# The mixer's step first in each place on TensorE, queries in quarters, keys and routing six places later, three query blocks kept

## What was changed

In every tick TensorE now runs the mixer's stage (`ahead.until`) before the pieces of the feed-forward. `index_rows` goes from tick 0 to tick 5, `weight_rows` and the last `add_rows` of a block from 2 to 3, the other three `add_rows` from 6, 10, 14 to 7, 11, 15. The queries, two pieces of eight products each in ticks 3 and 4, become four pieces in ticks 6 to 9, and the scores go from 5 to 10. ScalarE's and VectorE's pieces follow: `best_keys` from ticks 6 to 10 into 11 to 15, `route` from 11 to 15 into ticks 0 to 4 of the next block. The second query block of heads 5, 6 and 7 is loaded once, in tile 1, into memory that the later projection has left, and is used again in tiles 2 and 3, so six loads fall away. The waits of the shared bank are set anew for this order.

```diff
-    g_row = Space(K.sb, S0, mem.at).take(D)
+    over_S = Space(K.sb, S0, mem.at)
+    g_row, wq_kept = over_S.take(D), over_S.take(3, DC + 1, P)
...
+    KEPT = [(5, 1), (6, 1), (7, 1)]
...
+    def kept_at(n, s):
+        return KEPT.index((n % NH, s)) if n >= NH and (n % NH, s) in KEPT else None
+    def wq_loads(n, s):
+        return sum(kept_at(i, s) is None for i in range(n + 1))
...
                 for s in range(2):
-                    if n:
-                        sp.wait_ge(s_out, n)
-                    sp.dma_start(wq[:, s, :, :]...).then_inc(wq_in[s], 16)
+                    j = kept_at(n, s)
+                    if j is None:
+                        if n:
+                            sp.wait_ge(s_out, n)
+                        sp.dma_start(wq[:, s, :, :]...).then_inc(wq_in[s], 16)
+                    elif t == 1:
+                        sp.dma_start(wq_kept[:, j, :, :]...).then_inc(wq_kept_in[j], 16)
...
-            def queries(n, s):
+            def queries(n, s, half):
...
-                    if n > 2:
-                        pe.wait_ge(wT_kept, n - 2)
...
-                for c in range(DC):
+                for c in range(4 * half, 4 * half + 4):
...
             def index_rows(n):
...
+                if n > 1:
+                    pe.wait_ge(wT_kept, n - 1)
...
             def weight_rows(n):
                 G.await_(pe, "by_row", n)
-                pe.wait_ge(idxT_kept, min(n + 3, N))
+                pe.wait_ge(idxT_kept, min(n + 2, N))
+                if n + 2 < N:
+                    pe.wait_ge(s_kept, n + 3)
...
                 for tick in range(16):
-                    if tick == (0 if n else 2) and n + 1 < N:
-                        index_rows(n + 1)
-                    if tick == 2:
+                    ahead.until(n, tick)
+                    if tick == 3:
                         if 2 <= n:
                             add_rows(n - 2, 3)
                         if 1 <= n <= N:
                             weight_rows(n - 1)
-                    if tick in (3, 4) and n + 2 < N:
-                        queries(n + 2, tick - 3)
-                    if tick == 5 and n + 2 < N:
+                    if tick == 5 and n + 1 < N:
+                        index_rows(n + 1)
+                    if 6 <= tick < 10 and n + 2 < N:
+                        queries(n + 2, (tick - 6) // 2, tick % 2)
+                    if tick == 10 and n + 2 < N:
                         scores(n + 2)
-                    if tick in (6, 10, 14) and 1 <= n <= N:
-                        add_rows(n - 1, (tick - 6) // 4)
-                    ahead.until(n, tick)
+                    if tick in (7, 11, 15) and 1 <= n <= N:
+                        add_rows(n - 1, (tick - 7) // 4)
                     later_half.until(n, tick)
...
# ScalarE
-                    if tick == 2 and n == 0:
-                        exps(1)
+                    if tick == 3 and n + 1 < N:
+                        exps(n + 1)
-                    if tick in (3, 4) and 1 <= n <= N:
+                    if tick in (4, 5) and 1 <= n <= N:
                         ...
-                    if tick == 5 and n + 2 < N:
+                    if tick == 10 and n + 2 < N:
                         keep_queries(n + 2)
-                    if tick == 6 and n + 2 < N:
+                    if tick == 11 and n + 2 < N:
                         keep_scores(n + 2)
-                    if tick == 14 and n + 2 < N:
-                        exps(n + 2)
...
# VectorE
-                    if tick == (1 if n else 2) and n + 1 < N:
+                    if tick < 5 and 1 <= n < N - 1:
+                        route(n + 1, tick)
+                    if tick == 5 and n + 1 < N:
                         keep_rows(n + 1)
-                    if 6 <= tick < 11 and n + 2 < N:
-                        best_keys(n + 2, tick - 6)
                     if tick >= 11 and n + 2 < N:
-                        route(n + 2, tick - 11)
+                        best_keys(n + 2, tick - 11)
```

More of the change, by code:

```diff
@@ L244, in flow @@
     wq_in = [sem("wq_in0"), sem("wq_in1")]
+    KEPT = [(5, 1), (6, 1), (7, 1)]
+    wq_kept_in = [sem(f"wq_kept_in{j}") for j in range(len(KEPT))]
     tables = sem("tables")
@@ L410, in _ @@
                 for s in range(2):
-                    if n:
-                        sp.wait_ge(s_out, n)
-                    sp.dma_start(wq[:, s, :, :].rearrange("p c n -> p (c n)"),
-                                 K.wq_sk[2 * h + s]).then_inc(wq_in[s], 16)
+                    j = kept_at(n, s)
+                    if j is None:
+                        if n:
+                            sp.wait_ge(s_out, n)
+                        sp.dma_start(wq[:, s, :, :].rearrange("p c n -> p (c n)"),
+                                     K.wq_sk[2 * h + s]).then_inc(wq_in[s], 16)
+                    elif t == 1:
+                        sp.dma_start(wq_kept[:, j, :, :].rearrange("p c n -> p (c n)"),
+                                     K.wq_sk[2 * h + s]).then_inc(wq_kept_in[j], 16)
                 if h == 3 and t:
@@ L953, in before, with wq_of @@
                 yield from mixed(t)
-            def queries(n, s):
+            def wq_of(n, s):
+                j = kept_at(n, s)
+                return wq[:, s, :, :] if j is None else wq_kept[:, j, :, :]
+            def queries(n, s, half):
                 t = n // NH
-                if s == 0:
+                if s == 0 and half == 0:
                     Am.await_(pe, "h2T1", t)
@@ L962, in queries @@
                         pe.wait_ge(idxT_kept, n)
-                    if n > 2:
-                        pe.wait_ge(wT_kept, n - 2)
-                pe.wait_ge(wq_in[s], 16 * n + 16)
-                for c in range(DC):
-                    mm = pe.matmul(ps[:, 4, s * P:(s + 1) * P], wq[:, s, c, :], h2T[:, c, :],
+                j = kept_at(n, s)
+                if j is None:
+                    pe.wait_ge(wq_in[s], 16 * wq_loads(n, s))
+                else:
+                    pe.wait_ge(wq_kept_in[j], 16)
+                for c in range(4 * half, 4 * half + 4):
+                    mm = pe.matmul(ps[:, 4, s * P:(s + 1) * P], wq_of(n, s)[:, c, :], h2T[:, c, :],
                                    start=(c == 0), stop=(c == DC - 1))
-                if s == 1:
+                if s == 1 and half == 1:
                     mm.then_inc(q_out, 1)
@@ L974, in scores @@
                 for s in range(2):
-                    mm = pe.matmul(ps[:, 4, (2 + s) * P:(3 + s) * P], q_sb[:, s, :], wq[:, s, DC, :],
+                    mm = pe.matmul(ps[:, 4, (2 + s) * P:(3 + s) * P], q_sb[:, s, :], wq_of(n, s)[:, DC, :],
                                    start=True, stop=True)
@@ L1023, in _ @@
                 for s in range(2):
-                    queries(n, s)
+                    queries(n, s, 0)
+                    queries(n, s, 1)
                 scores(n)
@@ L1426, in _ @@
                     later_half.until(n, tick - 1)
-                    if tick == 2 and n == 0:
-                        exps(1)
                     if tick == 1 and 1 <= n <= N:
                         tanh(n - 1)
-                    if tick == 3 and n > NH and n % NH == 1:
-                        finish(n // NH - 1, 0)
-                    if tick in (3, 4) and 1 <= n <= N:
-                        if tick == 3:
+                    if tick == 3 and n + 1 < N:
+                        exps(n + 1)
+                    if tick in (4, 5) and 1 <= n <= N:
+                        if tick == 4:
                             keep_weights(n - 1)
-                        blocks(n - 1, tick - 3)
-                    if tick == 5 and n + 2 < N:
+                        blocks(n - 1, tick - 4)
+                    if tick in (5, 9) and n > NH and n % NH == 1:
+                        finish(n // NH - 1, (tick - 5) // 4)
+                    if tick == 10 and n + 2 < N:
                         keep_queries(n + 2)
-                    if tick == 6 and n + 2 < N:
+                    if tick == 11 and n + 2 < N:
                         keep_scores(n + 2)
-                    if tick == 7 and n > NH and n % NH == 1:
-                        finish(n // NH - 1, 1)
-                    if tick == 14 and n + 2 < N:
-                        exps(n + 2)
                     ahead.until(n, tick)
@@ L1910, in _ @@
                             (best_keys, route)[tick](1, part)
-                    if tick == (1 if n else 2) and n + 1 < N:
+                    if tick < 5 and 1 <= n < N - 1:
+                        route(n + 1, tick)
+                    if tick == 5 and n + 1 < N:
                         keep_rows(n + 1)
-                    if tick in (5, 9) and n > NH and n % NH == 1:
-                        finish(n // NH - 1, (tick - 5) // 4)
-                    if 6 <= tick < 11 and n + 2 < N:
-                        best_keys(n + 2, tick - 6)
+                    if tick in (7, 11) and n > NH and n % NH == 1:
```

(3 more changed lines are left out.)

## The program it belongs to

```python
def peer_ffn(h, w_q, sub_keys, u, v):                 # 8 heads, 16 experts each, 16384 experts
    q = (h @ w_q).reshape(b, t_len, H, 2, PEER_D_QUERY // 2)
    s = jnp.einsum('bthcd,hckd->bthck', q, sub_keys)
    s_top, i_top = lax.top_k(s, K)                    # best 16 keys of each half
    cand = (s_top[..., 0, :, None] + s_top[..., 1, None, :]).reshape(b, t_len, H, K * K)
    best, j = lax.top_k(cand, K)                      # best 16 pairs
    experts = i1 * nk + i2
    gates = jax.nn.softmax(best, axis=-1)
    ...
        act = jax.nn.gelu(jnp.einsum('cd,ckd->ck', xc, u[ec]))      # rows of u gathered
        return jnp.einsum('ck,ckd->cd', act * gc, v[ec])            # rows of v gathered

x = x + concat(y_nsa, y_rwkv) @ w_out                 # the mixer, needed before peer_ffn
x = x + peer_ffn(rms_norm(x, norm_ffn_g), ...)
out = rms_norm(x, norm_final_g)
```

## Where the time went without the edit

| | before |
|---|---|
| time, median of 3 runs | 1855.12 us (1848.63 to 1857.94) |
| time of the profiled execution | 1853.95 us |
| its span | 1852.2 us |
| TensorE matmuls busy | 1278.0 us (69%) |
| VectorE busy | 1144.5 us (62%) |
| GpSimd busy | 987.6 us (53%) |
| ScalarE busy | 486.2 us (26%) |
| DMA | 635.33 MB, of them 536.94 MB by the gathers |

### Its profile

How to read it: one execution, slowest core, us unless ns; L and a number is a source line. 1 busy time by engine, 2 the same in 40 slices (tenths; PEclk the granted TensorE clock), 3 DMA queues, 4 the chain that set the end, 5 groups by cost and what they waited for, 6 DMA issues and landing times.

```text
span 1852.2 us, 22134 instructions
## 1 busy us (share of the span) xinstructions
PE 1278.0 (69%) x7318; PEld 794.6 (43%) x7318; DVE 1144.5 (62%) x3184; ACT 486.2 (26%) x1554; POOL 987.6 (53%) x1075
## 2 busy tenths in 40 slices
PE   6999876876898687758866787588754444444333
PEld 5888644554674454436632344266322112212000
DVE  3334327666765668488766775877666666666650
ACT  1134412443112335422122454331121111111001
POOL 3000003564534567567656666666567666666773
PEclk9999876897988888779876797798877776666667
DMA  5430238899989999999999999999999999999996
GB/s 210 137 117 1 101 113 297 314 411 336 351 301 381 391 391 409 392 380 409 380 413 409 409 409 409 368 380 385 413 409 409 409 409 390 409 409 409 405 409 237
DMA packets 176000, 635.33 MB, mean 343 GB/s; under 512 B 20240, under 2 KB 26384, under 8 KB 174480
## 3 DMA queue, kind: packets, MB, share of 16 engines
q0 software_dynamic: 147456, 536.94, 74.1%
q1 hardware_dynamic: 18560, 79.73, 11.4%
q10 hardware_dynamic: 9872, 17.26, 2.6%
HBM read 626.11 MB, written 5.64 MB: 341 GB/s over the span
## 4 chain that ended last, share of the span: by engine, by line
PE 42%; DMA 21%; DVE 17%; POOL 9%; issue 7%; ACT 3%; ACTq 0%; SPq 0%; POOLq 0%; DVEq 0%
DMA sb<-in_peer_v,sb 13%; PE ps L1012 8%; DVE sb L1834 8%; DMA sb<-in_peer_u,sb 7%; PE ps L967 6%; PE ps L717 5%; POOL sb L514 4%; PE ps L556 4%; POOL sb L503 4%; PE ps L599 4%; PE ps L625 2%; PE ps L930 2%; PE ps L654 1%; PE ps L709 1%; PE ps L975 1%
## 5 line engine op out<-in xcount | busy, mean ns | idle before, releaser
L503 POOL DMA_INDIRECT sb<-in_peer_u,sb x512 | 486.3, 950 | 459.2 <-DVE sb L1819 252.8
L1834 DVE CUSTOM_DVE_ANT_0 sb<-sb,ps 128x1024 f32<-128x1024 f32 x512 | 619.8, 1214 | 165.6 <-DMA sb<-in_peer_u,sb 164.4
L514 POOL DMA_INDIRECT sb<-in_peer_v,sb x512 | 485.7, 949 | 385.9 <-PE ps L1012 238.4
L1012 PE MATMUL ps<-sb 128*32 128x512 f32 x2048 | 355.8, 827 | 353.7 <-DMA sb<-in_peer_v,sb 353.7
L1012 PEld LDWEIGHTS ps<-sb 128*32 128x32 f32 x2048 | 72.6, 135 | 539.8 <-issue 536.4
L967 PE MATMUL ps<-sb 128*128 128x128 f32 x1024 | 158.4, 323 | 26.4 <-ACT sb L1370 20.4
L967 PEld LDWEIGHTS ps<-sb 128*128 128x128 f32 x1024 | 151.2, 236 | 36.5 <-issue 36.0
L717 PE MATMUL ps<-sb 128*128 128x128 f32 (+1 forms) x960 | 126.1, 288 | 1.7 <-DVE sb L1593 1.2
L717 PEld LDWEIGHTS ps<-sb 128*128 128x128 f32 x960 | 118.6, 202 | 15.4 <-issue 11.6
L1378 ACT ACTIVATE sb<-sb 128x32 f32<-128x32 f32 x512 | 112.8, 307 | 1.6 <-issue 0.6
L1563 DVE CUSTOM_DVE_ANT_0 sb<-ps,sb 128x32 f32<-128x32 f32 (+4 forms) x96 | 37.0, 385 | 101.1 <-PE ps L625 61.2
(11 more groups left out here) (254 smaller groups left out, 1632.1 us busy)
## 6 DMA issues: line engine op xcount, KB each, us to landing
sb<-in_wq_sk SPq DMA_DIRECT2D x64, 576.0 KB, 7.8
sb<-in_w_out SPq DMA_DIRECT2D x8, 2048.0 KB, 11.3
sb<-in_w_ch SPq DMA_DIRECT2D x22, 512.0 KB, 4.3
sb<-in_w_ch ACTq DMA_DIRECT2D x20, 512.0 KB
sb<-in_peer_u,sb POOLq DMA_INDIRECT x512, 8.9
sb<-in_peer_v,sb POOLq DMA_INDIRECT x512, 8.8
sb<-in_x SPq DMA_DIRECT2D x8, 512.0 KB, 8.1
sb<-mixed_rows SPq DMA_DIRECT2D x3, 896.0 KB, 9.3
```

The lines of the kernel that those rows point to most:

```text
L503: pool.indirect_dma_start(u_ring[:, s, :], None, K.peer_u, bass.IndirectOffsetOnAxis(ap=idx[:, n % 4, j:j + 1], axis=0)).then_inc(u_in[s], 16)
L514: pool.indirect_dma_start(v_ring[:, s, :], None, K.peer_v, bass.IndirectOffsetOnAxis(ap=idxT[:, n % 4, g:g + 1], axis=0)).then_inc(v_in[s] ...
L1012: mm = pe.matmul(ps[32 * j:32 * j + 32, half, :], block[:, n % 2, 4 * j + q, :], v_ring[:, p % RING, half * 512:(half + 1) * 512], start=F ...
L1834: ttr(out=u_ring[:, s, :], in0=u_ring[:, s, :], in1=flat(ps[:, 2:4, :]), scale=1.0, scalar=0.0, op0=mul, op1=add, accum_out=z[:, n % 2, j: ...
```

## Forecast, written ahead of the run

The prediction took the transfer of gathered rows, at a DMA ceiling of 409 GB/s, to bound the loop. From 1855 us it took 6 us for bytes and 11 us for shorter waits: 1838 us, 8 chances in 10 between 1821 and 1857.

## Measured

Change in run time: +0.9%.

The changed kernel takes 1872.01 us (median of 6 runs, 1865.78 to 1880.87), the kernel before 1857.07 us in the same comparison: a ratio of 1.009, 95% interval 1.0062 to 1.0117. It is slower, by 0.9%. Scores, key search and routing moved by five ticks each, not by the six of the title.

The account below looks back on a forecast made before the run.

Parts of the forecast that it names:

- The bytes: Query-weight loads: six of 576 KB fall away, 4.3 us gained in saturated tile 3 and 2 us in tile 2.
- The mixer's stage first: In the recurrences, mixer ahead of feed-forward pieces, with smaller queries, shortens waits: 7 of 19 us, 3 of 11, 1 elsewhere.
- The row it was read from: First recurrence: VectorE waits 14.3 us for one mixer product behind feed-forward pieces; the next `u` gather starts 11.2 us late.
- the other moves are free: Whole loop: the sum 1855 - 6 - 11 has no term for moving scores, keys, routing, index rows and `v` rows.
- strongest counter-case: Indices turned and kept in one tick: 1.5 us in each of some 24 blocks, about 1885 us; slower by over 0.5%: 0.09.

## Looking back

### Why the prediction was wrong

The kernel was forecast at 1838 us, from 1821 to 1857; it took 1872, with the kernel before at 1857. Below, a ratio is a kernel's time over that of the kernel before in the same comparison, so 1.009 is the changed kernel; a block is one head of one tile, 32 in all.

**The bytes: right.** Six loads of 576 KB fall away; they were counted as 6 us, 4.3 of them in the last tile. Making all 64 loads again, in the changed kernel with `w_out` loaded ahead, cost 9.6 us (1.0096 against 1.0044), give or take 6 us, so 6 is not shown to be too low. From the first dot product of block 24 to that of block 31 took 4.4 us more in that kernel than with 58 loads.

**The mixer's stage first: right in way, near in size, not where it was counted.** It was counted, with the smaller query pieces, as 11 us: 7 in the first recurrence, 3 in the last, 1 in the other. The stage first alone, on the kernel before, took 0.52% (9.6 us) off, give or take 0.24%, and the DMA rate from 500 to 600 us rose from 333 to 389 GB/s; in the changed order it is worth 0.7%, though the rate there is 370 GB/s with the mixer last and 375 with it first, so the other moves fill most of that gap too. But in the profiled executions blocks 0 to 3 gave 12 us that the forecast didn't count, blocks 4 to 7 gave some 10 (7 were counted), blocks 8 to 12 lost 10, and blocks 17 to 20, where 3 us of gain were counted, lost 4. That the sum comes near 11 is in part luck. The row it was read from was read in part wrongly, too: VectorE stood 14.3 us for a mixer product said to stand behind feed-forward pieces, but for 8.7 us of this TensorE ran other products of the mixer itself (until 514.9 us), and for 3.75 us queries. Only the second part is what the stage first takes out of the way; the same wait was 7.5 us with the stage first alone, and 2.6 us in the changed kernel.

**The step that failed: that the other moves are free.** The sum had only these two terms. The moves of scores, keys, routing, index rows and `v` rows stood in it with zero, though they are most of the diff, and so did what the queries' later place costs. By the runs they cost about 1.9%: from 0.9948 (mixer first alone) to 1.0096 (all the moves, no kept loads, `w_out` loaded ahead) is 1.5%, give or take 0.4%, and the `w_out` delay is 0.46% more, give or take 0.3%. Gains of 0.5% and 0.5% against 1.9% make the measured 0.9%.

**The main cause, as far as it is shown,** is two delays that the later ticks made. Mending both took 17 us off and turned 1.009 (1.0062 to 1.0117) into 0.9996 (0.9981 to 1.0011):

- *A load behind a load.* SyncE's queue issues in the order of the program. The 4 MB of `w_out` stand behind the query weights of the tile's last block, which wait for scores; the scores went from tick 5 to 10. The load left at 941.2 instead of 930.6 us, and TensorE stood 13.8 and 11.6 us for it in the mixers of the last two tiles. Putting it ahead removed both waits and gave 0.46% (1.009 to 1.0044), 8.4 us of it seen in blocks 12, 13, 20 and 21. It did not remove all that stood there: GpSimd's stop for a slot of `v` was 9.8 us and then 10.5, as TensorE now waited 11.2 us for rows of `v`. The Trainium skill, "Trainium Kernel Development and Optimization", Key Constraints, says that transfers of the SyncE, ScalarE and GpSimd queues share the same 16 DMA engines; here the load that came late ran among gathers at 395 GB/s (941 to 956 us), and its first half took 14.5 us from issue to landing, against 10.5 before.
- *Made and kept in one tick.* VectorE ends routing in tick 4, TensorE makes the index rows in tick 5, behind the mixer's stage, and VectorE fetches them in tick 5. VectorE doesn't pass on to the dot products that free `u` slots: 38 us of waits against 6.3 before, and 12.3 with the mixer's stage last. Fetching a tick later, with the queries behind, cut them from 39.0 to 2.5 us and the time by 0.48%. Rows and queries moved together, so that the wait itself is what cost is not shown. The forecast named this wait as its strongest counter-case, at 1.5 us in each of 24 blocks (36 us; measured were 38 us, in 15 waits), but charged all of it, to 1885 us, and gave slower 9 chances in 100. By the run, 36.5 us less of wait went with 9 us less of time; why so little is open (VectorE is busy for 61% of the span, and its waits for rows of `u`, 252.1 us, stayed at 255.5). The Trainium skill, "PSUM — Partial Sum Buffer", Engine vs sequencer instructions, calls VectorE's queue strictly first-in, first-out; the trace agrees, as no dot product passes the waiting copy.

**What stays open** is the other 1.0%, between 0.9948 and 1.0096 less the 0.48% of the index rows. By the starts of the blocks it lies mostly in 8, 12, 16 and 20, together 203.5 us with both delays mended, 183.1 in the kernel before with the mixer first. `add_rows` a tick later cost 0.85% in the old order, yet a tick earlier gave nothing in the new one (1.0038 against 1.0044), and the whole `v` side back did not help (1.0079, slower by a little more than its interval). Gathers of `v` 22 instead of 20 ticks behind those of `u` gave 0.6% in the changed kernel, and the four blocks took 171.1 us there while the others between 8 and 22 got 34 us longer, so slots of `v` still matter. Which of the keys' pieces it is that makes the early `v` side useless was not isolated.

### What to carry to other kernels

When pieces of work on in-order engines move to later ticks, list for every piece who waits on it, the load queue included: a load that waits for a late piece holds up each load behind it. Where one engine makes something and another fetches it, try a tick of slack between the two. Read from the trace what a waiting engine's releaser was doing all that time before you charge the wait to one piece. Test a reordering part by part, since the best place of one piece depends on the others': here one part alone was faster by 0.5%, and the same part with the other moves and fewer loads slower by 0.9%. And compare the starts of the blocks, not only waits in sum: the loss lay in four blocks of 32.

### What the runs showed that had not been expected

- The value of one tick depends on the order around it: `add_rows` one tick later cost 0.85% on one order, and one tick earlier gave 0.06% on another, within its interval.
- The mixer first, in the old order, raised GpSimd's wait for `v` slots (238.4 to 259.3 us over the loop) and still shortened the run, so that wait in sum is no measure of the time. The wait for the index rows isn't either: it rose from 38 to 116 us in a kernel that was 0.6% faster.
- With a wait mended, another can take its place: with `w_out` ahead TensorE no longer stood 13.8 us for the load, but 11.2 us for rows of `v`, and the 13.8 us were worth about 3 us in blocks 12 and 13.
- Gathers with loads among them ran at 409 GB/s from 1550 to 1800 us of the kernel before, and six loads of 576 KB, 8.6 us at that rate, were worth 9.6 us by the ratios, give or take 6.
